# Window-attention scores contracted over the 64 rows of one head, two heads alternating on the two halves of the array

## The chip, the cores and the metric

The program runs on one core of a Trainium2 chip. The metric is the device time of the whole program in microseconds (us); three runs of the kernel before gave 1344.98 to 1346.6, with a median of 1346.16.

## What is computed

Two requests of 256 tokens pass through two layers of an encoder. Each layer adds a token mixer and then a mixture of experts, and the change lies in the mixer's local (window) attention:

```
z = h @ W_in          # columns: c_q, c_kv, k_rope, q_B, k_B, v_B, g_A, g_B
y_A = MLA(c_q, c_kv, k_rope) @ W_oA          # dense latent attention, 8 heads
y_B = window_attention(q_B, k_B, v_B) @ W_oB # 8 query heads of 64, 2 key heads of 64
x = x + (sigmoid(g_A) * y_A + sigmoid(g_B) * y_B) @ W_out

s = einsum(q, k) * 64**-0.5 + bias, masked to |q - k| <= 128
m = max(max(s), sink);  e = exp(s - m);  p = e / (sum(e) + exp(sink - m));  o = p @ v
```

A score is thus a dot product over the 64 numbers of a head. All of this is fp32.

## The kernel before

The 512 tokens of both requests are handled together: T = 512, S = 256 per request, P = 128. Each engine has its own program, and the engines meet at semaphores.

**Operands of the window scores.** The projection leaves queries in `qBT`: plane n // 2 holds heads n and n + 1 (n even), the even one in rows (partitions) 0 to 63, the odd one in rows 64 to 127. The two key heads are copied into `kz` four times: plane [g, 0] has key head g in rows 0 to 63, plane [g, 1] has the same in rows 64 to 127 (ACT at lines 696 and 697, DVE at 957 and 958). The other half of each plane is set to zero by POOL at lines 557 and 558 (semaphore `kz_zero`). A product of both query heads (128 rows) with a zero-padded plane then gives one head's scores.

**The attention loop.** PE runs one loop (lines 1289 to 1356) with n over 16 heads and three steps more: heads 0 to 7 are window heads, 8 to 15 are the latent (MLA) ones. A turn n holds, in this order: for even n from 4, the products with the values of heads n - 4 and n - 3 (lines 1290 to 1304, which run on two halves of the array's columns); the transposes of the probabilities of head n - 2 (lines 1305 to 1315); the scores of head n, 4 matmuls of 256 columns into banks 2 * (n % 2) and 2 * (n % 2) + 1 (lines 1326 to 1341); then a projection for the latent heads (`project`, all into bank 7, each waiting until ACT and DVE have copied the one before). `PROJ_AFTER` says which: projection n - 1 in turns 1 to 6, none in turn 7. In turn 0 two value products follow the scores, in turn 1 two more follow the projection. The scores of turn 0 come ahead of the waits for `cT_act` and `cT_dve` (lines 1343, 1344), the end of copies on ACT and DVE.

**The other engines in the same loop.** DVE in turn n first takes the reciprocal of head n - 1's row sums (line 999, which waits for that head's exponentials), then scales and biases head n's scores into `soft` (line 1010), takes the maxima (1015) and their negatives (1016, semaphore `negmax_ready`), and copies a half of the projection. ACT computes the exponentials of head n (line 778, `exp_done`), and copies transposed probabilities (752), outputs (757) and the other half of the projection (741, 743 and 745). POOL multiplies by the reciprocals (603, `prob_ready`), which PE's transposes wait for.

**Helpers.** Nearly all matmuls are recorded at line 1191 (`mm`), the probability transposes at 1313. An fp32 matmul is recorded as two instructions, each with a weight load of its own.

Of the kernel before, what the change touches and what calls it, by code (L numbers as in the profile page):

```python
# [14 lines left out]
P = 128  # L15
D = 1024
L = 2
S = 256
# [3 lines left out]
H = 8  # L22
NOPE, ROPE, DV = 64, 32, 64
D_CQ, D_C = 384, 256
KVB, HD = 2, 64
# [66 lines left out]
def encoder_kernel(nc, x_prompt, x_sample, rel_bias, w_in, ln_cq, ln_ckv, w_uq, w_ukv, w_oa,  # L92
# [3 lines left out]
    with ctx:  # L96
# [3 lines left out]
        def sem(name):  # L100
            return ctx.enter_context(nc.semaphore(name))
# [132 lines left out]
        qBT = qBT_.rearrange("p (m t) -> p m t", m=4)  # L234
        kz = kz_.rearrange("p (g e t) -> p g e t", g=2, e=2)
        vB = vB_.rearrange("p (c n) -> p c n", c=C)
        cT = cT_.rearrange("p (k t) -> p k t", k=5)
        qh = qk_[:, 0:4 * T].rearrange("p (j e t) -> p j e t", j=2, e=2)
        kh = qk_[:, 4 * T:8 * T].rearrange("p (j e t) -> p j e t", j=2, e=2)
# [53 lines left out]
        bank = [ctx.enter_context(nc.psum_tensor(f"bank{i}", [P, 512], F32)) for i in range(8)]  # L293
# [28 lines left out]
        cT_ps, cT_act, cT_dve = sem("cT_ps"), sem("cT_act"), sem("cT_dve")  # L322
        v_ps, v_done = sem("v_ps"), sem("v_done")
        scores_ps, negmax_ready, exp_done = sem("scores_ps"), sem("negmax_ready"), sem("exp_done")
        probT_ps, probT_done = sem("probT_ps"), sem("probT_done")
        rowinv_ready, prob_ready, kz_zero = sem("rowinv_ready"), sem("prob_ready"), sem("kz_zero")
        o_ps, oT_done = sem("o_ps"), sem("oT_done")
        gain_in = sem("gain_in")
        proj_ps, proj_act, proj_dve = sem("proj_ps"), sem("proj_act"), sem("proj_dve")
# [22 lines left out]
        HEADS = 2 * H  # L352
# [25 lines left out]
        def cT_bank(t):  # L378

            return bank[t if t < 4 else t - 2]  # L380

        def z_bank(t):
            return bank[4 + t % 4]
# [151 lines left out]
        def _(pool):  # L535
# [6 lines left out]
            for l in range(L):  # L542
# [11 lines left out]
                    pool.drain().then_inc(w_in0_low, 1)  # L554
                pool.wait_ge(layer_done, pool.snap(passes_before) * C + C)
                pool.nop(nofuse=True)
                pool.memset(kz[64:128, :, 0, :], 0.0)
                pool.memset(kz[0:64, :, 1, :], 0.0)
                pool.drain().then_inc(kz_zero, 1)

                if l == 0:
                    pool.wait_ge(bias_sb, 1)
# [621 lines left out]
        def _(pe):  # L1184
# [5 lines left out]
            def mm(out, lhsT, rhs, first, last):  # L1190
                return pe.matmul(out, lhsT, rhs, start=first, stop=last)  # L1191

            def mm3(out, a, b, first, last):

                mm(out, a[0], b[1], first, False)
                mm(out, a[1], b[0], False, False)
                return mm(out, a[0], b[0], False, last)
# [13 lines left out]
            for l in range(L):  # L1211
# [4 lines left out]
                for t in range(NZ):  # L1216
# [14 lines left out]
                    b = z_bank(t)  # L1231
                    for k in range(KD):
                        if l == 0 and t < 3 and k == 2:
                            norm_transposes(l, t + 1)
                        if t < 8:
                            w = in_parts[part]
                            tok = slice(t % 4 * P, (t % 4 + 1) * P)
                            m = mm3(b[:, 0:PARTS[part][1]], [h[:, k, tok] for h in hT_in], (w.high[:, k, :], w.low[:, k, :]), k == 0, k == KD - 1)
                        else:
                            w = in_parts[part] if t < NZ_K else k_part  # L1240
                            col = slice(t % 2 * P, (t % 2 + 1) * P)
                            m = mm3(b[:, :], (w.high[:, k, col], w.low[:, k, col]), [h[:, k, :] for h in hT_in], k == 0, k == KD - 1)
# [5 lines left out]
                for t in range(6):  # L1248
                    if t >= 4:
                        pe.wait_ge((cT_act, cT_dve)[t % 2], l * 3 + 2)  # L1250
                    for c in range(C):
                        src = ctok[:, c, t * P:(t + 1) * P] if t < 5 else kr4[:, c, :]
                        m = pe.transpose(cT_bank(t)[:, c * P:(c + 1) * P], src, ident)
                    m.then_inc(cT_ps, 1)
                pe.wait_ge(z_act, l * NZ_OUT + NZ_OUT)
                pe.wait_ge(z_dve, l * NZ_OUT + NZ_OUT)
                pe.wait_ge(kz_zero, l + 1)
                pe.wait_ge(bias_in, (l + 1) * (16 * H))
                ukv = ukv_raw.rearrange("p k (h n) -> p k h n", h=H)

# [21 lines left out]
                def gate_product(j, m):  # L1282

                    w = chunk_parts[j % 2]
                    for k in range(KD):
                        i = 8 + m * KD + k
                        mm3(bank[4 * (j % 2) + 2 + m][:, :], (w.high[:, i, :], w.low[:, i, :]), [h[:, k, :] for h in hT_gate], k == 0, k == KD - 1)

                for n in range(HEADS + 3):
                    if n >= 4 and n % 2 == 0:  # L1290

                        m_ = (n - 4) // 2
                        pe.wait_ge(probT_done, l * HEADS + 2 * m_ + 2)
                        if m_ >= 1:
                            pe.wait_ge(oT_done, l * H + m_)
                        for b in range(2):
                            for k in range(2):
                                for e in range(2):
                                    h = 2 * m_ + e
                                    v = (vB[:, 2 * b + k, (h // 4) * HD:(h // 4 + 1) * HD] if h < H  # L1300
                                         else vA[:, 2 * b + k, (h - H) * DV:(h - H + 1) * DV])
                                    m = mm(bank[6][e * DV:(e + 1) * DV, b * S:(b + 1) * S], v,
                                           probT[:, e, b, k].rearrange("p i q -> p (i q)"), k == 0, k == 1)
                        pe.drain().then_inc(o_ps, 1)
                    if 2 <= n < HEADS + 2:
                        m_ = n - 2
                        pe.wait_ge(prob_ready, l * HEADS + m_ + 1)
                        if m_ >= 1:
                            pe.wait_ge(probT_done, l * HEADS + m_)
                        for b in range(2):  # L1310
                            for i in range(2):
                                for k in range(2):
                                    m = pe.transpose(bank[4 + b][:, (k * 2 + i) * P:(k * 2 + i + 1) * P],  # L1313
                                                     soft[:, m_ % 2, 2 * b + i, k * P:(k + 1) * P], ident)
                        m.then_inc(probT_ps, 1)
                    if n == HEADS + 1:

                        pe.wait_ge(hT_gate_low, l * 2 + 2)
                        pe.wait_ge(chunk0_low, l * 3 + 3)
                        pe.wait_ge(exp_done, l * HEADS + HEADS)  # L1320
                        gate_product(0, 0)
                    if n == HEADS + 2:
                        gate_product(0, 1)
                    if n in PROJ_BEFORE:
                        project(PROJ_BEFORE[n])
                    if n < HEADS:
                        if n >= 2:
                            pe.wait_ge(exp_done, l * HEADS + n - 1)
                        if n >= H:
                            j, e = (n - H) // 2, n % 2  # L1330
                            pe.wait_ge(proj_act, l * 12 + 3 * j + 2 + e)
                            pe.wait_ge(proj_dve, l * 12 + 3 * j + 2 + e)
                        for b in range(2):
                            for i in range(2):
                                q0 = b * S + i * P
                                if n < H:
                                    q, k_ = qBT[:, n // 2, q0:q0 + P], kz[:, n // 4, n % 2, b * S:(b + 1) * S]
                                else:
                                    q, k_ = qh[:, j % 2, e, q0:q0 + P], kh[:, j % 2, e, b * S:(b + 1) * S]
                                m = mm(bank[2 * (n % 2) + i][:, b * S:(b + 1) * S], q, k_, True, True)  # L1340
                        m.then_inc(scores_ps, 1)
                    if n == 0:
                        pe.wait_ge(cT_act, l * 3 + 3)
                        pe.wait_ge(cT_dve, l * 3 + 3)
                        pe.wait_ge(ukv_in, l * 16 + 16)
                        value_rows(0)
                        value_rows(1)
                        pe.wait_ge(wq_built, l + 1)
                        pe.wait_ge(wk_built, l + 1)
                    if n in PROJ_AFTER:  # L1350
                        project(PROJ_AFTER[n])
                    if n == 1:
                        value_rows(2)
                        value_rows(3)
                        pe.drain().then_inc(dense_used, 1)
                        pe.wait_ge(v_done, l * C + C)
                pe.wait_ge(oT_done, l * H + H)

                for j in range(KD):
# [10 lines left out]
                    for m in range(2):  # L1370
                        for k in range(4):
                            i = 4 * m + k
# [62 lines left out]
                for c in range(1, C + 1):  # L1435
                    m = mm(bank[7][:, c * NE:(C + 1) * NE], tri_ones[:, P:2 * P], picks[:, 0:(C + 1 - c) * NE], False, c == C)
# [73 lines left out]
                with pe.Fori(0, n_pass):  # L1510
# [3 lines left out]
                    for k in range(2):  # L1514
                        for c in range(C):
                            m = mm(bank[7][:, 0:PAIRS], at_slot_r[:, k, c, :], token_vals[:, k, c, :], k == 0 and c == 0, k == 1 and c == C - 1)
                    m.then_inc(table_ps, 1)
                    pe.wait_ge(weights_ready, l + 1)
                    for k in range(2):
                        for c in range(C):  # L1520
                            m = mm(bank[6][:, 0:PAIRS], at_slot_r[:, k, c, :].bitcast(F32), one_pair[:, k, c, :], k == 0 and c == 0, k == 1 and c == C - 1)
# [3 lines left out]
                    for r in range(PAIRS):  # L1525
                        i, units = r // 2 - 1, range(4 * (r % 2), 4 * (r % 2) + 4)
# [37 lines left out]
```

## Time and profile before

| | |
|---|---|
| median of three runs | 1346.16 us |
| the profiled execution | 1347.34 us |
| its span in the profile | 1345.5 us |
| mean granted clock of TensorE | 0.976 |
| PE busy / weight loads busy | 92% / 60% of the span |
| DVE / ACT / POOL busy | 40% / 31% / 17% |
| window heads, layer 0 | about 93 to 151 us of the span |
| window heads, layer 1 | about 752 to 810 us of the span |

The span is the time from the first to the last recorded instruction. PE is TensorE's matmuls, PEld its weight loads, DVE VectorE, ACT ScalarE, POOL GpSimd; a q behind a name is that engine's sequencer. In a timeline row the bracket tells how long the engine was idle before it and what ended the idle time. The granted clock is the share of TensorE's full clock of 2.4 GHz.

### The profile page before, as it was taken

The page shows a single profiled execution, that of the slowest core. Times are in us where ns is not written, and L with a number is a line of the kernel's source. Part 1 is how long each engine was busy: PE and PEld are TensorE (multiplying, and loading weights), DVE is VectorE, ACT ScalarE, POOL GpSimd, SP SyncE. Part 2 cuts the span into 40 slices and gives each one's busy share as a digit, 9 for nine tenths or more (in the row PEclk, how much of TensorE's full clock was granted, in tenths as well). Part 3 has the DMA queues.
Part 4 walks back from the last instruction along what each step waited for, and adds up shares of the span by engine and source line. Part 5 has one row for each costly group of instructions (what it writes and reads, how often), then busy time and mean ns, then how long its engine had stood idle before and what let it go on. Part 6 is the DMA issues. An engine that isn't in the chain of part 4 may idle for free.

```text
span 1345.5 us, 15984 instructions
## 1 busy us (share of the span) xinstructions
PE 1239.2 (92%) x5820; PEld 809.1 (60%) x5820; DVE 542.5 (40%) x835; ACT 414.1 (31%) x808; POOL 229.2 (17%) x246
## 2 busy tenths in 40 slices
PE   4998889999996999999999888899999689999997
PEld 4865557777773444444488555577778544445443
DVE  3345552343333233433463464434324513333335
ACT  4415662222221212222252357422222222122222
POOL 1433540000102111110323336200010021111100
PEclk9999999999996999999999999999999889999999
DMA  9503003333326999999912110043333679999992
GB/s 288 191 2 94 1 1 110 94 94 125 143 99 260 417 415 416 416 415 417 374 38 98 46 49 1 7 148 90 87 140 125 235 266 416 416 416 416 416 413 83
DMA packets 119737, 278.47 MB, mean 207 GB/s; under 512 B 13264, under 2 KB 75216, under 8 KB 103280
## 3 DMA queue, kind: packets, MB, share of 16 engines
q1 hardware_dynamic: 111968, 259.01, 50.9%
q0 software_dynamic: 6400, 13.74, 3.1%
q10 hardware_dynamic: 1296, 4.72, 0.9%
q8 instruction: 48, 0.79, 0.2%
q14 instruction: 25, 0.20, 0.1%
HBM read 279.52 MB, written 8.40 MB: 214 GB/s over the span
## 4 chain that ended last, share of the span: by engine, by line
PE 84%; DVE 6%; DMA 3%; ACT 3%; issue 2%; DVEq 1%; POOL 0%; ACTq 0%; SPq 0%; POOLq 0%
PE bank L1191 78%; PE bank L1450 2%; DMA ring<-w_up 2%; PE bank L1313 1%; ACT arena L778 1%; DMA ring<-w_in 1%; DVE small L1015 1%; DVE arena L867 1%; DMA arena<-token_rows,idx 1%; PE bank L1206 1%; PE bank L1490 1%; ACT arena L782 1%; PE bank L1387 1%; DVE arena L1010 0%; DVE small L1019 0%
## 5 line engine op out<-in xcount | busy, mean ns | idle before, releaser
L1191 PE MATMUL bank<-arena 128*64 128x512 f32 (+4 forms) x1410 | 320.2, 518 | 18.0 <-ACTq L753 9.8
L1191 PEld LDWEIGHTS bank<-arena 128*64 128x64 f32 (+2 forms) x1410 | 141.9, 151 | 170.6 <-issue 133.8
L1191 PE MATMUL bank<-ring,arena 128*64 128x512 f32 (+1 forms) x800 | 189.8, 606 | 3.6 <-issue 2.5
L1191 PE MATMUL bank<-y_parts,chosen 128*128 128x512 f32 x512 | 134.1, 405 | 0.2
L1191 PEld LDWEIGHTS bank<-ring,arena 128*64 128x64 f32 (+1 forms) x800 | 60.7, 141 | 119.9 <-issue 119.2
L1144 DVE TENSOR_TENSOR x<-x,bank 128x512 f32<-128x512 f32 x128 | 88.1, 688 | 59.0 <-PE bank L1191 58.8
L1191 PE MATMUL bank<-hT_gate_low,w_chunk_high 128*128 128x512 f32 x256 | 103.8, 406 | 3.5 <-issue 3.1
L1191 PEld LDWEIGHTS bank<-y_parts,chosen 128*128 128x128 f32 x512 | 91.2, 189 | 22.7 <-issue 3.5
L1191 PE MATMUL bank<-hT_gate_high,w_chunk_low 128*128 128x512 f32 x256 | 102.1, 399 | 0.0
L1191 PE MATMUL bank<-hT_gate_high,w_chunk_high 128*128 128x512 f32 x256 | 101.8, 398 | 0.0
L1162 DVE TENSOR_TENSOR arena<-arena,bank 128x256 f32<-128x256 f32 x32 | 13.5, 421 | 204.3 <-ACT arena L835 204.3
L603 POOL TENSOR_TENSOR arena<-arena,small 128x1024 f32<-128x1024 f32 x32 | 61.3, 1915 | 133.9 <-DVE small L999 133.9
L848 ACT ACTIVATE y_parts<-bank,small 128x512 fp32r<-128x512 f32 x64 | 44.0, 687 | 127.9 <-PE bank L1191 127.9
L889 DVE TENSOR_TENSOR w_chunk_low<-ring,w_chunk_high 128x3072 fp32r<-128x3072 f32 x14 | 47.0, 3359 | 83.9 <-ACT w_chunk_high L659 83.9
L1174 DVE SCALAR_TENSOR_TENSOR y_parts<-bank,small,y_parts 128x512 fp32r<-128x512 f32 x64 | 48.1, 751 | 77.1 <-ACT y_parts L848 77.1
L835 ACT ACTIVATE arena<-bank 128x256 f32<-128x256 f32 x32 | 12.3, 384 | 201.9 <-PE bank L1191 201.9
L638 POOL MEMSET arena<- 128x1024 f32 x24 | 22.9, 953 | 258.1 <-PE bank L1450 258.1
L659 ACT ACTIVATE w_chunk_high<-ring 128x3072 fp32r<-128x3072 f32 x14 | 38.8, 2772 | 87.5 <-DMA ring<-w_in 87.3
L1191 PEld LDWEIGHTS bank<-hT_gate_low,w_chunk_high 128*128 128x128 f32 x256 | 48.7, 190 | 21.2 <-issue 10.1
L640 POOL DMA_INDIRECT arena<-token_rows,idx x32 | 32.1, 1003 | 163.9 <-DVE idx L1152 137.3
L1191 PEld LDWEIGHTS bank<-hT_gate_high,w_chunk_high 128*128 128x128 f32 x256 | 48.6, 190 | 11.9
L1191 PEld LDWEIGHTS bank<-hT_gate_high,w_chunk_low 128*128 128x128 f32 x256 | 48.7, 190 | 11.0
(202 smaller groups left out, 1883.5 us busy)
## 6 DMA issues: line engine op xcount, KB each, us to landing
ring<-w_gate SPq DMA_DIRECT2D x32, 1024.0 KB, 14.8
ring<-w_up SPq DMA_DIRECT2D x32, 1024.0 KB, 17.3
ring<-w_down SPq DMA_DIRECT2D x32, 1024.0 KB, 17.2
arena<-w_gate SPq DMA_DIRECT2D x32, 1024.0 KB, 14.8
arena<-w_up SPq DMA_DIRECT2D x32, 1024.0 KB, 17.8
arena<-w_down SPq DMA_DIRECT2D x32, 1024.0 KB, 17.9
ring<-w_in SPq DMA_DIRECT2D x36, 512.0 KB, 6.4
arena<-w_out SPq DMA_DIRECT2D x8, 1024.0 KB, 6.3
```

Of the source, the lines that this page charges most:

```text
L603: pool.tensor_tensor(p_, p_, rowinv[:, n % 2, :].unsqueeze(2).broadcast_to([P, C, S]), ALU.mult).then_inc(prob_ready, 1)
L638: pool.memset(xrows[:, r % 4, :], 0.0)
L640: pool.indirect_dma_start(out=xrows[:, r % 4, :], out_offset=None, in_=token_rows, in_offset=bass.IndirectOffsetOnAxis(ap=idx[:, r:r + 1], ...
L659: act.activation(part.flat_high, part.flat, ACT.Copy).then_inc(w_high, 1)
L778: e = act.activation(soft[:, n % 2, c, :], soft[:, n % 2, c, :], ACT.Exp, bias=negmax[:, n % 2, c:c + 1], scale=1.0, accum_out=rowsum[:, n ...
L848: act.activation(y_parts[r // 2 % 2][:, 0, n, half * 512:(half + 1) * 512], bank[4 + half][:, :], ACT.Copy, scale=w_slot[:, r:r + 1]).then ...
L889: dve.tensor_tensor(part.flat_low, part.flat, part.flat_high, ALU.subtract).then_inc(w_low, 1)
L1144: dve.tensor_tensor(part, part, bank[6 + n % 2][:, :], ALU.add).then_inc(combine_done, 1)
L1162: dve.tensor_tensor(hid[:, n, :], silu[:, n, :], bank[2][:, F:2 * F], ALU.mult).then_inc(hid_done, 1)
L1174: dve.scalar_tensor_tensor(out=y[:, 1, n, cols], in0=bank[4 + half][:, :], scalar=w_slot[:, r:r + 1], in1=y[:, 0, n, cols], op0=ALU.mult, ...
L1191: return pe.matmul(out, lhsT, rhs, start=first, stop=last)
L1450: m = pe.transpose(bank[u][:, k * P:(k + 1) * P], xrows[:, r % 4, at:at + P], ident)
```

## The change

The zeroing of `kz` and its semaphore go. In even turns n below 8, PE issues the scores of heads n and n + 1 together, alternating: each matmul contracts only the 64 rows of its head, in the upper or the lower half of the array, with the halves writing different banks. Turn 0's pair waits for `cT_act` and `cT_dve` first, since the odd head's banks hold transposes up to then. Turns 2, 4 and 6 wait until DVE has read out the pair before. Odd turns below 8 issue no scores. The latent heads are as before.

```diff
-        rowinv_ready, prob_ready, kz_zero = sem("rowinv_ready"), sem("prob_ready"), sem("kz_zero")
+        rowinv_ready, prob_ready = sem("rowinv_ready"), sem("prob_ready")
...
-                pool.memset(kz[64:128, :, 0, :], 0.0)
-                pool.memset(kz[0:64, :, 1, :], 0.0)
-                pool.drain().then_inc(kz_zero, 1)
...
-                pe.wait_ge(kz_zero, l + 1)
...
-                    if n < HEADS:
+                    if n < H and n % 2 == 0:
+
                         if n >= 2:
-                            pe.wait_ge(exp_done, l * HEADS + n - 1)
-                        if n >= H:
-                            j, e = (n - H) // 2, n % 2
-                            pe.wait_ge(proj_act, l * 12 + 3 * j + 2 + e)
-                            pe.wait_ge(proj_dve, l * 12 + 3 * j + 2 + e)
+                            pe.wait_ge(negmax_ready, l * HEADS + n)
+                        else:
+                            pe.wait_ge(cT_act, l * 3 + 3)
+                            pe.wait_ge(cT_dve, l * 3 + 3)
                         for b in range(2):
                             for i in range(2):
                                 q0 = b * S + i * P
-                                if n < H:
-                                    q, k_ = qBT[:, n // 2, q0:q0 + P], kz[:, n // 4, n % 2, b * S:(b + 1) * S]
-                                else:
-                                    q, k_ = qh[:, j % 2, e, q0:q0 + P], kh[:, j % 2, e, b * S:(b + 1) * S]
+                                for e in range(2):
+                                    rows = slice(e * HD, (e + 1) * HD)
+                                    m = mm(bank[2 * e + i][:, b * S:(b + 1) * S], qBT[rows, n // 2, q0:q0 + P],
+                                           kz[rows, n // 4, e, b * S:(b + 1) * S], True, True)
+                                    if b == 1 and i == 1:
+                                        m.then_inc(scores_ps, 1)
+                    if H <= n < HEADS:
+                        j, e = (n - H) // 2, n % 2
+                        pe.wait_ge(exp_done, l * HEADS + n - 1)
+                        pe.wait_ge(proj_act, l * 12 + 3 * j + 2 + e)
+                        pe.wait_ge(proj_dve, l * 12 + 3 * j + 2 + e)
+                        for b in range(2):
+                            for i in range(2):
+                                q0 = b * S + i * P
+                                q, k_ = qh[:, j % 2, e, q0:q0 + P], kh[:, j % 2, e, b * S:(b + 1) * S]
                                 m = mm(bank[2 * (n % 2) + i][:, b * S:(b + 1) * S], q, k_, True, True)
                         m.then_inc(scores_ps, 1)
                     if n == 0:
-                        pe.wait_ge(cT_act, l * 3 + 3)
-                        pe.wait_ge(cT_dve, l * 3 + 3)
                         pe.wait_ge(ukv_in, l * 16 + 16)
```

## Rows read from the trace of the kernel before

**Rows 1.** The page's chain that ended last, by engine.
```profile
PE 84%; DVE 6%; DMA 3%; ACT 3%; issue 2%; DVEq 1%; POOL 0%; ACTq 0%; SPq 0%; POOLq 0%
```

**Rows 2.** Chain of waits in time: start us, us, what; one period.
```profile
115.26 0.51 ACT arena L778
...
117.44 0.60 ACT arena L743
...
122.80 0.24 issue
123.04 1.06 PE bank L1313 x8
124.11 1.74 PE bank L1191 x8
...
125.87 0.69 DVE arena L1010
```

**Rows 3.** Timeline: turns 3 to 5 (start us, us, engine line, what).
```profile
118.08 4.72 PE L1191 MATMUL bank<-arena 128*128 128x512 f32 x22 [0.63 <-ACT arena L743]
...
128.26 1.89 PE L1191 MATMUL bank<-arena 128*128 128x256 f32 x8
...
130.95 0.18 DVE L999 RECIPROCAL small<-small 128x4 f32<-128x4 f32 x1 [1.44 <-ACTq L785]
...
131.16 1.29 DVE L1010 SCALAR_TENSOR_TENSOR arena<-bank,arena 128x512 f32<-128x512 f32 x2
...
131.64 4.72 PE L1191 MATMUL bank<-arena 128*128 128x512 f32 x22 [1.48 <-ACT arena L741]
```

**Rows 4.** Timeline: turns 0 to 2 of layer 0.
```profile
93.67 1.89 PE L1191 MATMUL bank<-arena 128*128 128x256 f32 x8
...
95.98 0.68 DVE L969 COPY arena<-bank 64x512 f32<-64x512 f32 x1
...
96.79 1.29 DVE L1010 SCALAR_TENSOR_TENSOR arena<-bank,arena 128x512 f32<-128x512 f32 x2
96.80 3.67 PE L1191 MATMUL bank<-ring,arena 128*128 128x512 f32 x8 [1.23 <-issue]
...
101.89 0.18 DVE L999 RECIPROCAL small<-small 128x4 f32<-128x4 f32 x1 [2.17 <-ACTq L785]
...
102.23 1.29 DVE L1010 SCALAR_TENSOR_TENSOR arena<-bank,arena 128x512 f32<-128x512 f32 x2 [0.16 <-PE bank L1191]
...
109.45 1.09 PE L1313 MATMUL bank<-cst,arena 128*128 128x128 f32 x8 [2.11 <-ACT arena L730]
```

**Rows 5.** Timeline: turn 8, value products on column halves, transposes, scores.
```profile
146.34 1.95 PE L1191 MATMUL bank<-arena 128*64 128x256 f32 x16 [1.76 <-ACTq L753]
...
148.50 0.86 PEld L1313 LDWEIGHTS bank<-cst,arena 128*128 128x128 f32 x8 [0.67 <-issue]
148.53 1.06 PE L1313 MATMUL bank<-cst,arena 128*128 128x128 f32 x8 [0.24 <-issue]
...
149.43 1.89 PE L1191 MATMUL bank<-arena 128*128 128x256 f32 x8
```

**Rows 6.** Stretches of 4 us: busy us of each engine, PEclk, DMA share, GB/s.
```profile
106.00:110.00 4.00, 1.89 (x9) 0.83 (x8) 0.53 (x2) 3.29 (x11) 1.89 (x1) 1.00 0.29 82
...
202.00:206.00 4.00, 3.06 (x13) 2.68 (x14) 2.04 (x2) 1.84 (x4) 0.89 (x1) 0.69 0.02 4
206.00:210.00 4.00, 4.00 (x17) 3.23 (x16) 0.00 (x0) 0.00 (x0) 0.00 (x0) 0.89 0.00 0
...
860.00:864.00 4.00, 1.99 (x10) 1.89 (x10) 3.11 (x3) 1.91 (x5) 1.96 (x1) 0.78 0.02 4
864.00:868.00 4.00, 4.00 (x15) 3.20 (x14) 0.00 (x0) 0.90 (x2) 0.00 (x0) 0.79 0.00 0
```

**Rows 7.** Timeline of PE at the end of the attention loop, layer 0.
```profile
197.19 1.95 PE L1191 MATMUL bank<-arena 128*64 128x256 f32 x16 [2.20 <-ACTq L753]
199.38 1.06 PE L1313 MATMUL bank<-cst,arena 128*128 128x128 f32 x8 [0.24 <-issue]
202.94 1.48 PE L1313 MATMUL bank<-cst,arena 128*128 128x128 f32 x8 [2.50 <-POOL arena L603]
```

**Rows 8.** The zeroing on POOL, by its first line (line 558 alike).
```profile
L557 POOL MEMSET arena<- x2: 946/946/946, 3.2 to 676.5; 64x1024 f32 x2
```

## The prediction

> **What bounds the kernel now.** I read the page's chain first: 84% of what ended last is PE [rows 1], so the first guess would be that any PE work removed is time gained. The change lies in one stage only, though, the eight window heads of each layer, so I followed the chain of waits there in order of time. It is a closed loop through three engines, and it passes PE only in even turns [rows 2]: the scores of an even head (8 records, 1.74 us) release DVE's line 1010; its maxima release the exponentials on ACT; behind these comes the copy of the projection (117.44), which releases PE [rows 2, 3]. PE then runs 22 records (the next projection and the value products), the transposes and the next even head's scores, and DVE's line 1010 starts 0.02 us after those [rows 2]. Such a period, two heads, takes 13.55 us (118.08 to 131.64) [rows 3].
>
> The odd head's scores are not in it. In turn 5 they start at 128.26 and last 1.89 us, after which PE is idle for 1.48 us until ACT's copy comes; DVE takes them up at 131.16, which is 0.03 us after the end of its reciprocal (130.95 + 0.18) for the head before, and that reciprocal waits for exponentials [rows 3]. So odd scores lie in a hole of PE and end no wait. There is one exception: in turn 1 DVE's line 1010 waits for PE, but only 0.16 us beyond its reciprocal [rows 4].
>
> **The change part by part.** *Zeroing.* Two memsets of 0.95 us go from POOL in each layer, at 3.2 and 676.5 us [rows 8], long before scores at 93.67 [rows 4]. Nothing waits for them; I cost this at 0, as also `kz_zero`. POOL was waiting for other engines around them, so nothing moves if they go.
>
> *New wait of turns 2, 4, 6.* The pair waits for the maxima of head n - 1 instead of the exponentials of head n - 2. These maxima are needed by exponentials, which end ahead of ACT's copy (117.44 for turn 4) [rows 2], and PE's scores start at 124.11 [rows 2]. It never comes last: 0.
>
> *Odd scores taken out of odd turns.* 1.74 us of PE each, four times per layer. They fill holes, so the gain is 0, but for 0.16 us in turn 1. What they leave is a longer hole (below).
>
> *Even turns: a pair in place of one head.* The trace has no matmul on row halves. The lower bound is perfect overlap of the two heads: 1.74 us, as now, so 0. The upper bound is none: 16 records in 3.5 us. The nearest row is the value products, 16 records of 256 columns on the two column halves: they take 1.95 us [rows 5], not 16 x 0.22 = 3.5, so halves do overlap in fp32 on this array, and next to full-array work there is 0.24 us of PE idle ("issue") behind them [rows 2, 5, 7]. In the 22 records of [rows 3], six are projection records of 512 columns, which at twice the 0.22 us of a 256-column record's length are 2.6 us; 4.72 - 2.6 = 2.1 is left for the value products, so the entry costs some 0.2 too. I take the pair like them: 0.24 + 1.95 = 2.19 us, which is 0.45 more than 1.74, on the path in turns 2, 4 and 6 of both layers: 6 x 0.45 = **2.7 us**. The exit's 0.24 falls before a projection, ahead of the hole: 0.
>
> *Turn 0.* Today head 0's scores run at 93.67, under DVE's four copies, and DVE goes on with line 1010 at 96.79, right behind the last copy (95.98 + 0.68) [rows 4]. The pair now waits for those copies, so it can't start before 96.80, and DVE sits idle for its 1.95 us (PE is idle before, so no entry cost). Head 0's softmax comes 1.95 us later, the reciprocal of 101.89 too, and head 1's start at 102.23 gets back the 0.16: 1.8 us. The value products are queued behind the pair, but they have a hole of 2.11 us ahead of 109.45 [rows 4]. Everything up to those transposes hangs on head 1's exponentials, so 2 layers x 1.8 = **3.6 us**.
>
> *The clock.* PE's holes grow by the scores no longer in them. Turn 3: 0.63 + 1.74 = 2.4 us; turn 5: 1.48 + 1.74 = 3.2 [rows 3]; turn 7: 1.76 + 1.74 = 3.5 [rows 5]; before turn 0's scores: 1.23 + 1.74 = 3.0; before turn 2's transposes: 2.11 + 1.8 - 0.45 = 3.5 [rows 4]. Today the granted clock stays at 1.00 in this stage, with holes up to 2.1 us (106 to 110 us) [rows 6]. At the end of the loop a hole of 2.50 us, with only 1.06 us of work between it and the hole behind the products, is followed by the lower level, 1.2 GHz of 2.4 [rows 7]: 0.69 and 0.89 in two stretches, which is (0.31 + 0.11) x 4 = 1.7 us of full-clock time lost. Layer 1 lost (0.22 + 0.21) x 4 = 1.7 the same way [rows 6]. The 2.20 us hole ahead of 197.19 brought no fall [rows 7]. So four holes per layer are longer than one that was followed by a fall. Bounds: no fall at all, 0; a fall at all ten holes at full price, 17 us. I take three falls per layer (a fall seems to depend on more than the hole's length) at 1.3 us, since part of the slow stretch lies under the rest of a hole or over work off the path: 6 x 1.3 = **7.8 us**. Gains are excluded here, as the clock of the stage is full now.
>
> **Sum.** 2.7 + 3.6 + 7.8 = 14.1 us. Behind the loop the layer is PE-bound and starts later by as much; the DMA share of the chain is 3% [rows 1], and the weights' buffers come free with the same work. The profiled execution took 1347.34 us: 1361.4. It stands 1.2 above the median of 1346.16, so the median becomes **1360.3**.
>
> **Rivals.** *The clock holds* (chance 0.18). Only the waits remain: 6.3 us, 1352.5. For it: 2.1 and 2.2 us did no harm. Against: 3.2 and 3.5 are far beyond.
>
> *The halves do not overlap* (0.12): the change doesn't do what it says. The even head's last matmul then ends about 3.0 us after the first start. Turn 0 costs 3.0 - 0.16 = 2.9, twice 5.8; the others 3.0 + 0.24 - 1.74 = 1.5, six times 9. Holes shrink again by 1.5, so one fall per layer stays: 2.6. Together 17.4: 1363.6. The column halves speak against it [rows 5].
>
> *A half's weight load is not hidden* (0.07). A load of 128 columns takes 0.107 us (0.86 / 8) [rows 5]. Hidden, 8 records of scores take 1.89 us [rows 5]; if in each half load and matmul alternated, it would be 8 x (0.107 + 0.22) = 2.6 us for the pair, 0.8 more: 8 x 0.8 = 6.4, with four falls instead of six: 6.3 + 6.4 + 5.2 = 17.9, 1364.1. The Trainium skill ("TensorE: Matmul & The Clock Gate", Part 3) says that a load overlaps running matmuls only where their row groups differ; here the full-array scores contradict it, since load and matmul share all rows and still take 1.89 us rather than 2.6, and no row shows it for halves.
>
> *Faster: odd scores were holding the loop* (0.05). The place is DVE's line 1010 in odd turns; it decides if that instruction starts more than 0.2 us behind its reciprocal. Then eight times 1.74 us would go, less 6.3: 7.6 us gained, 1338.6. The trace has 0.03 us in turn 5 and 0.16 in turn 1 [rows 3, 4], so this is nearly excluded.
>
> *The delay is swallowed* (0.06) by a transfer or a later wait: about 1347. Against it: 3% of DMA in the chain.
>
> **How the numbers follow.** The forecast has 0.52; its own range is 1354.5 to 1367. Two in ten are left out by 1350.5 to 1370: the low end holds the clock rival, the high end all ten falls at full price (6.3 + 17 = 23.3 over 1346.2). A measurement of this kernel tells about 0.2%, 2.7 us, from no change. Faster by more: 0.05. Within: 0.07, the swallowed case and a little of the clock rival. Slower: 0.88.
>
> **What would show it.** Right: DVE's line 1010 of head 0 at about 98.8 instead of 96.79; the pairs' 16 records in about 1.95 us; periods of 14.0 us or, after a fall, 15 instead of 13.55; holes of 3 us in turns 5 and 7, and PEclk below 1.00 in the 4 us behind some of them. Wrong: pairs of 2.6 or 3.5 us; PEclk 1.00 throughout; or a period shorter than 13.55 us, which would mean that odd scores did end a wait.

## The result and the profile after

The changed kernel takes 1362.42 us in the median of four runs (1358.49 to 1366.9); the kernel before, run beside it, 1345.62 (1344.98 to 1346.6). The ratio is 1.0123, with a 95% interval of 1.0105 to 1.0141: slower by 1.2%. The forecast was 1360.3, in a range of 1350.5 to 1370. The profiled execution took 1358.49 us with a span of 1356.6, 11.1 us longer than the span of before; it is the fastest of its four runs. The runs of the changed kernel spread over 8.4 us, those of before over 1.6; but the kernel before, run more often beside the experiments, spread over 5.2 us (17 runs), 7.3 (22) and 6.4 (9), so the spreads tell little.

In the changed kernel all lines stand 3 or 4 lower: `mm` is line 1188, the transposes 1309, DVE's scores 1007, the reciprocal 996, the exponentials 775.

The chain of waits of the changed kernel in layer 0, in order of time (start us, us, what), turn 0, turn 2 and turn 4 with what releases them:

```profile
94.72 2.14 DVEq L967
...
96.99 3.80 PE bank L1188 x16
100.80 0.67 DVE arena L1007
...
113.43 1.09 PE bank L1309 x8
114.52 1.98 PE bank L1188 x16
116.50 0.67 DVE arena L1007
...
121.61 0.60 ACT arena L740
...
122.25 6.34 PE bank L1188 x22
...
128.84 1.06 PE bank L1309 x8
129.90 1.98 PE bank L1188 x16
```

These answer to [rows 2, 4]. The loop is the same, PE in even turns and nothing of the odd ones. The pair's 16 records take 1.98 us where 8 took 1.74 [rows 2], so the two heads do overlap. In turn 0 the pair waits for the end of DVE's copies and then takes 3.80 us, since the clock is at its lower level. The 22 records of 122.25 take 6.34 us instead of 4.72, for the same reason, and the period with them (122.25 to the next such records at 137.62) takes 15.37 us where it was 13.56 [rows 3].

The timeline of PE in the changed kernel shows the holes (in brackets):

```profile
96.99 3.78 PE L1188 MATMUL bank<-arena 64*128 64x256 f32 x16 [3.01 <-DVEq L967]
...
113.43 1.09 PE L1309 MATMUL bank<-cst,arena 128*128 128x128 f32 x8 [3.42 <-ACT arena L727]
...
122.25 6.34 PE L1188 MATMUL bank<-arena 128*128 128x512 f32 x22 [2.15 <-ACT arena L740]
...
137.62 4.72 PE L1188 MATMUL bank<-arena 128*128 128x512 f32 x22 [3.01 <-ACT arena L738]
...
152.51 3.39 PE L1188 MATMUL bank<-arena 128*64 128x256 f32 x16 [3.29 <-ACTq L750]
```

The forecast had 3.0, 3.5, 2.4, 3.2 and 3.5 us for these five. A fall of the clock shows in the records behind a hole: three of the five have one (3.80 us for the pair, 6.34 for the 22 records, 3.39 where the 16 products took 1.95 before). The holes of 3.42 and 3.01 us, ahead of 113.43 and 137.62, have none. In layer 1 all five are followed by one; behind the hole of 3.67 us it comes after the transposes:

```profile
760.08 3.48 PE L1188 MATMUL bank<-arena 64*128 64x256 f32 x16 [3.01 <-DVEq L967]
...
776.16 1.09 PE L1309 MATMUL bank<-cst,arena 128*128 128x128 f32 x8 [3.67 <-ACT arena L727]
777.19 6.41 PE L1188 MATMUL bank<-arena 64*128 64x256 f32 x22
...
786.50 6.37 PE L1188 MATMUL bank<-arena 128*128 128x512 f32 x22 [2.03 <-ACT arena L740]
...
801.91 6.14 PE L1188 MATMUL bank<-arena 128*128 128x512 f32 x22 [3.01 <-ACT arena L738]
...
818.22 3.48 PE L1188 MATMUL bank<-arena 128*64 128x256 f32 x16 [3.29 <-ACTq L750]
```

So eight of ten holes were followed by a fall, and their length does not tell which: 2.03 and 2.15 us were, 3.42 and one of 3.01 were not. And the clock, over the window heads of each layer, before and after (columns as in [rows 6]; the whole stretch is one row):

```profile
92.00:160.00 68.00, 57.15 (x268) 35.92 (x268) 39.90 (x68) 37.15 (x107) 23.23 (x14) 1.00 0.18 47
752.00:830.00 78.00, 67.28 (x308) 42.44 (x308) 44.56 (x77) 45.77 (x133) 31.68 (x18) 1.00 0.15 41
```

```profile
92.00:160.00 68.00, 51.72 (x242) 30.02 (x243) 35.04 (x62) 33.25 (x93) 19.35 (x12) 0.90 0.18 47
752.00:830.00 78.00, 60.12 (x271) 35.02 (x270) 39.48 (x69) 38.54 (x107) 23.84 (x21) 0.89 0.15 41
```

The granted clock was 1.00 in both stretches and is 0.90 and 0.89 now.

### The profile page after: what moved, and what is told of

It is laid out like the page before. It is cut to its first block, busy times and chain, and to the rows that moved or that the text cites. A ratio compares the mean times of both kernels' runs of the same rounds, so it can differ in the third digit from the quotient of the medians.

```text
span 1356.6 us, 15976 instructions
## 1 busy us (share of the span) xinstructions
PE 1240.2 (91%) x5820; PEld 802.5 (59%) x5820; DVE 540.2 (40%) x835; ACT 414.2 (31%) x808; POOL 225.4 (17%) x242
## 3 DMA queue, kind: packets, MB, share of 16 engines
q10 hardware_dynamic: 1296, 4.72, 0.9%
## 4 chain that ended last, share of the span: by engine, by line
PE 84%; DVE 5%; ACT 3%; DMA 3%; issue 2%; DVEq 2%; ACTq 1%; SPq 0%; POOLq 0%
PE bank L1188 78%; PE bank L1455 2%; DMA ring<-w_up 2%; PE bank L1309 2%; ACT arena L775 1%; DVE small L1012 1%; ACT arena L779 1%; DMA ring<-w_in 1%; DVE arena L864 1%; DMA arena<-token_rows,idx 1%; PE bank L1495 1%; PE bank L1203 1%; PE bank L1392 1%; DVE arena L1007 0%; DVEq L1011 0%
## 5 line engine op out<-in xcount | busy, mean ns | idle before, releaser
L1188 PE MATMUL bank<-arena 128*64 128x512 f32 (+5 forms) x1410 | 322.3, 540 | 33.0 <-ACTq L750 12.9
L1188 PEld LDWEIGHTS bank<-arena 128*64 128x64 f32 (+3 forms) x1410 | 136.8, 159 | 192.0 <-issue 149.6
```

## The experiments

Ratios are to the kernel before on the same chip, with their 95% intervals in brackets. "Window clock" is the granted clock of 92 to 160 and of 752 to 830 us.

**e1: turn 0's wait alone.** The kernel before with the waits moved.

```diff
+                        if n == 0:
+                            pe.wait_ge(cT_act, l * 3 + 3)
+                            pe.wait_ge(cT_dve, l * 3 + 3)
                         if n >= 2:
                             pe.wait_ge(exp_done, l * HEADS + n - 1)
...
                     if n == 0:
-                        pe.wait_ge(cT_act, l * 3 + 3)
-                        pe.wait_ge(cT_dve, l * 3 + 3)
```

> The kernel before with one edit: turn 0's scores wait for the cT copies, as in the change; zero-padded keys and one head per turn stay. My theory (the delay of turn 0 is 1.8 us per layer on the path, falls of the clock come on top where holes grow): plus 3.6 us, and plus up to 3 more if the hole of 3.0 us ahead of the scores is followed by a fall; 1349.5 to 1353. Rival (turn 0's wait is swallowed, all of the loss is in the pairs): 1346.

Measured: 1352.28 us, ratio 1.0052 [1.0035, 1.0068], or 7 us (4.7 to 9.2); window clock 0.97 and 0.98. The timeline of e1:

```profile
96.40 2.71 PE L1191 MATMUL bank<-arena 128*128 128x256 f32 x8 [3.01 <-DVEq L970]
98.91 4.58 PE L1191 MATMUL bank<-ring,arena 128*128 128x512 f32 x8
```

The hole of 3.01 us is there with padded keys too, and the eight value records behind it take 4.58 us instead of 3.67 [rows 4]. So the wait and its fall stand without any row halves. The rival of a swallowed delay falls.

**e2: turn 0 given back.** Heads 0 and 1 are issued one per turn as before, each on its 64 rows, pairs in turns 2, 4 and 6.

```diff
-                    if n < H and n % 2 == 0:
+                    if n < 2:
+                        rows = slice(n * HD, (n + 1) * HD)
...
+                    if 2 <= n < H and n % 2 == 0:
+                        pe.wait_ge(negmax_ready, l * HEADS + n)
```

> The changed kernel with turn 0 given back: head 0's scores ahead of the cT waits, head 1's in turn 1, each on its 64 rows alone; the pairs of turns 2, 4 and 6 stay. My theory: the pairs cost 0.24 us each on the path (1.4 us in all) and the holes of turns 3, 5 and 7 bring three or so falls per layer at 1.5 us: 1352 to 1357. Rival without the clock: 1347.6. Rival that the loss lies in turn 0: 1346.

Measured: 1352.00 us, 1.0044 [1.0029, 1.0060], 5.9 us; window clock 0.95 and 0.91. The loss is thus not turn 0's alone, nor is it what 1.4 us of pairs would give. Its trace has falls behind the holes of turns 3 and 7 in both layers and of turn 5 in layer 1. It has one more in layer 1, behind a hole of only 1.04 us with head 0's half-row scores ahead of it, where the kernel before has 1.23 us behind full-row scores and no fall (3.67 us [rows 4]):

```profile
756.40 5.37 PE L1188 MATMUL bank<-ring,arena 128*128 128x512 f32 x8 [1.04 <-issue]
```

**e3: the holes filled.** The changed kernel with four unused matmuls in every hole.

```diff
+                def filler(banks):
+                    for b in range(2):
+                        for i in range(2):
+                            q0 = b * S + i * P
+                            mm(bank[banks[i]][:, b * S:(b + 1) * S], qBT[:, 0, q0:q0 + P], qBT[:, 1, b * S:(b + 1) * S], True, True)
...
                         else:
+                            filler((0, 1))
                             pe.wait_ge(cT_act, l * 3 + 3)
...
+                    if n in (3, 5, 7):
+                        if n >= 5:
+                            pe.wait_ge(oT_done, l * H + (n - 3) // 2)
+                        filler((6, 6))
...
                         value_rows(3)
+                        pe.wait_ge(v_done, l * C + 2)
+                        filler((5, 5))
```

> The changed kernel with four idle matmuls of 256 columns (results unused, into banks 0 and 1, 5 or 6) in each of the five holes of a layer, so that PE is about as busy as before while every wait of the change stays. My theory: the granted clock stays full in the window stage, only the waits remain, 3.6 + 1.4 = 5.0 us: 1351, and the runs agree as closely as those of before. Rival (the loss is the pairs and waits themselves, the clock is a side show): 1360 to 1362.

Measured: 1351.47 us, 1.0043 [1.0028, 1.0058], 5.8 us; window clock:

```profile
92.00:160.00 68.00, 58.15 (x288) 36.79 (x288) 37.95 (x64) 33.86 (x96) 20.62 (x13) 0.97 0.19 47
752.00:830.00 78.00, 66.86 (x348) 42.70 (x347) 42.95 (x73) 42.61 (x119) 29.89 (x26) 1.00 0.16 41
```

This settles that the holes cost time by the clock: 40 unused matmuls were added (5 holes, 4 each, 2 layers), no wait was taken away, and the kernel got faster by 1.0123 - 1.0043 = 0.8% of 1345.6, 10.8 us, give or take 3 by the two intervals. The eight runs spread over 5.4 us, as closely as the 17 of the kernel before beside them (5.2). In layer 0 one fall is left, behind the shortened hole before turn 2 (in layer 1 a hole of 2.14 us at the same place has none):

```profile
112.21 1.30 PE L1315 MATMUL bank<-cst,arena 128*128 128x128 f32 x8 [2.15 <-ACT arena L727]
113.44 6.20 PE L1188 MATMUL bank<-arena 64*128 64x256 f32 x22
```

**e5: both together.** e2 with the filler of turns 3, 5 and 7.

> The changed kernel with turn 0 given back (as e2_turn0_single) and idle full-array matmuls in the holes of turns 3, 5 and 7 (as e3_filled). My theory: only the pairs' 0.24 us remain, 6 x 0.24 = 1.4 us: 1347. Rival (the holes matter little, the pairs themselves cost): 1352 as e2_turn0_single.

Measured: 1347.15 us, 0.9999 [0.9989, 1.0009]; window clock 1.00 and 0.98. The pairs by themselves are not to be told from nothing: 1.4 us is 0.1%, at the edge of the interval. (The 0.98 is the fall behind 1.04 us of e2, here too in layer 1 alone.) Against e2 the filler brought 0.45%, 6 us. In its trace the pairs still take 1.98 us.

**e4: the heads of a pair in sequence.**

```diff
-                        for b in range(2):
-                            for i in range(2):
-                                q0 = b * S + i * P
-                                for e in range(2):
-                                    rows = slice(e * HD, (e + 1) * HD)
+                        for e in range(2):
+                            rows = slice(e * HD, (e + 1) * HD)
+                            for b in range(2):
+                                for i in range(2):
+                                    q0 = b * S + i * P
```

> The changed kernel with the two heads of a pair one after the other (all four matmuls of the even head, then the odd head's four) instead of alternating. My theory: a half's own matmuls take 1.75 us, so the even head's scores come as early as before, the odd head's fill 1.7 us of the hole, and turn 0's 3.6 us and its falls remain: pairs of 3.5 us, 1350 to 1355. If row halves also overlap across the two blocks of four, or alternation is what costs little, the pair stays near 2 us and the time near 1362.

Measured: 1358.64 us, 1.0098 [1.0081, 1.0114]. I had expected 1350 to 1355, so my theory missed something. The waits did nearly as forecast: in the chain the even head's scores take 1.93 to 1.94 us (forecast 1.75), and the hole of turn 5 shrank to 2.04 us from 3.01. The pair takes some 2.95 us, not 3.5 (20 records with the pair in them take 4.88 us here and 3.91 in the changed kernel, where the pair takes 1.98), so the second block of four overlaps the first in part. What differed was turn 0:

```profile
97.17 5.62 PE L1188 MATMUL bank<-arena 64*128 64x256 f32 x16 [3.00 <-DVEq L967]
102.72 4.95 PE L1188 MATMUL bank<-ring,arena 128*128 128x512 f32 x8
```

PE was busy without a gap from 97.17 us on, and the clock stayed low until the full-row records behind the pair had run for some us (0.50 from 100 to 104 us, 0.84 from 104 to 108). That led to a question for the next two runs: does work on half of the array lift the clock less?

**e12: the same sequence with padded keys,** all 128 rows in every matmul, zeroing and its wait restored.

```diff
-                            rows = slice(e * HD, (e + 1) * HD)
+                            rows = slice(0, P)
```

> e4_in_sequence with zero-padded keys, so each head's scores use all 128 rows; order and waits as in e4_in_sequence. If work on half of the array is what kept the clock low there, this takes turn 0's 3.6 us and a fall per layer as e1_turn0_wait, 1350 to 1353. If order and waits were the cause, 1358 as e4_in_sequence.

Measured: 1352.90 us, 1.0038 [1.0023, 1.0053], against 1.0098 [1.0081, 1.0114] for e4, which differs in the rows and the zeroing alone. The stretches of turn 0 in layer 1, e4 first, then e12 (the column before the last two is the clock):

```profile
758.00:762.00 4.00, 1.76 (x6) 1.49 (x8) 2.03 (x3) 0.00 (x0) 0.00 (x0) 0.83 0.01 4
762.00:766.00 4.00, 4.00 (x13) 2.89 (x12) 2.27 (x4) 0.00 (x0) 0.00 (x0) 0.50 0.00 0
766.00:770.00 4.00, 4.00 (x6) 1.50 (x5) 1.75 (x5) 2.68 (x9) 0.99 (x1) 0.50 0.00 0
```

```profile
758.00:762.00 4.00, 1.79 (x6) 1.49 (x7) 2.01 (x3) 0.00 (x0) 0.00 (x0) 0.85 0.00 0
762.00:766.00 4.00, 4.00 (x14) 3.13 (x13) 2.49 (x4) 0.00 (x0) 0.00 (x0) 0.72 0.00 0
766.00:770.00 4.00, 4.00 (x11) 1.76 (x10) 1.75 (x6) 3.17 (x10) 1.21 (x1) 1.00 0.00 0
```

Both are fully busy from 762; with full rows the clock comes back, with one half at a time it does not in these stretches. Layer 0 shows the same (100 to 104 us: 0.50 against 0.75).

**e6: the filler on half of the rows.** e3 with `qBT[0:64, ...]` for both operands.

> As e3_filled, but the idle matmuls contract only rows 0 to 63, so they keep PE as busy for as long but use half of the array. In the profiled execution of e4_in_sequence the clock stayed at the lower level for 10.2 us although PE ran without a gap from 97.17 us, on one half of the array at a time. Theory that work on half of the array holds or lifts the clock less than full work: falls come back, 1354 to 1362. Rival that only busy time counts: as e3_filled, 1351.5.

Measured: 1355.01 us, 1.0060 [1.0043, 1.0077]; window clock 0.97 and 0.98. Against e3's 1.0043 [1.0028, 1.0058] the intervals overlap, so whether half-array filler is worse remains open; it is far better than none (1.0123). The traces point to worse: behind half-row filler, holes of 1.96 and 1.94 us before turn 2's transposes are followed by a fall in both layers (the transposes take 1.97 us instead of 1.09), where e3 has a fall in one layer of two.

**e9, e10, e11: long fillers,** one run each: ahead of turn 0's waits, 40 unused matmuls per layer on all rows, 40 on one half, or 80 alternating.

> The changed kernel with 40 idle matmuls of 256 columns over all 128 rows (results unused) ahead of turn 0's waits, 17.5 us of PE work per layer. A measurement of the clock, not of time. Theory that the granted clock follows how much of the array works: 1.00 throughout this stretch. It comes back in about 17.5 - 3 = 14 us per layer.

> As e9_long_full, but the idle matmuls contract rows 0 to 63 alone. Theory (half of the array counts less): the clock falls to the lower level inside the stretch or stays there, so that 40 matmuls take up to 35 us instead of 17.5. Rival (only busy time counts): 1.00 throughout and the time of e9_long_full.

> As e9_long_full, but each idle matmul is replaced by a pair on the upper and the lower rows, alternating, into two banks (80 matmuls). If the halves overlap as in the change's pairs they take 17.5 us as the 40 full ones do, at clock 1.00; if overlap is partial in a longer stream, 20 us or more. If they do not overlap: 35 us.

Measured: 1392.03, 1390.75 and 1385.39 us in one run each. The first records of each, in the same order; they hold the filler and the 16 records of the pair behind it (40 matmuls are 80 records):

```profile
93.69 19.36 PE L1188 MATMUL bank<-arena 128*128 128x256 f32 x96
```

```profile
94.74 19.26 PE L1188 MATMUL bank<-arena 64*128 64x256 f32 x96
```

```profile
93.79 19.26 PE L1188 MATMUL bank<-arena 64*128 64x256 f32 x176
```

The clock was 1.00 from 96 to 120 us in all three. So the rival won in e10: one half at work for 17 us holds a full clock. Together with e4 and e12: work on one half held the clock but did not lift it. Why is open. And in e11 the 160 filler records and the pair take as long as 80 and the pair in e9: the overlap of two halves is complete, 19.26 / 176 = 0.11 us a record against (19.36 - 1.98) / 80 = 0.22.

**e7: the value products behind the scores.** The chain showed what to move: in turns 4 and 6 the products of two earlier heads stand between ACT's copy and the next scores. This is the kernel before, padded keys and all, with the block moved.

```diff
-                    if n >= 4 and n % 2 == 0:
+                    if n >= H and n % 2 == 0:
+                        value_products(n)
...
+                    if n in (4, 6):
+                        value_products(n)
                     if n == 0:
```

(The new call stands behind the scores. ACT waits for `o_ps` ahead of its copies of the probabilities in these turns, and copies the output after the projection.)

> The kernel before (padded keys, one head per turn) with the value products of turns 4 and 6 behind the scores instead of ahead of the transposes, and ACT's copies moved to match. My theory of the loop (value products lie on the path from ACT's projection copy to DVE's line of the next even head): DVE starts 2.4 us earlier in turns 4 and 6, then PE becomes the bound of the hole, so 1.2 us less per period, four to six times: 1338 to 1342. If PE's total of work in the stage bounded it: 1345.6.

Measured: 1341.38 us, 0.9963 [0.9949, 0.9976], 5 us faster; window clock 1.00 and 1.00. The chain in layer 0 from turn 4 to turn 6 is now all PE:

```profile
118.01 2.84 PE bank L1197 x6
120.86 0.87 PE bank L1322 x8
121.73 3.61 PE bank L1197 x24
...
125.58 1.96 PE bank L1197 x4
127.53 0.87 PE bank L1322 x8
128.41 4.30 PE bank L1197 x14
132.71 0.87 PE bank L1322 x8
```

**e8: e7 with the pairs** of turns 2, 4 and 6.

> As e7_late_products, with the change's pairs in turns 2, 4 and 6 and turn 0 as before. With the products moved, PE has no hole in turns 5 and 7 left unless odd scores go, so here the pairs could pay: theory: period bound by DVE and ACT, 0.3 to 0.9 us shorter than e7's less 0.24 for the pair, and holes under 2 us so few falls: 1337 to 1342. If falls of the clock come back in turns 3 and 7: 1342 to 1346.

Measured: 1344.24 us, 0.9985 [0.9970, 0.9999]; window clock 0.95 and 0.96. By their intervals e7 and e8 touch, but e7's median is 2.9 us lower, on the same chip. My theory was wrong in that the pairs would shorten the period: from turn 4's transposes to turn 6's it is 11.9 us in both (e7: 120.86 to 132.71 in the chain above; e8: 122.84 to 134.75), where it was 13.6 before. In e8 the chain between these goes through ACT again, its copy behind the products, the exponentials and the projection copy; PE has a hole (1.15 us ahead of 131.90, and 2.15 in turn 3), and the falls are back, the one behind turn 3 among them (4.54 us for six records that take 2.84 below):

```profile
131.26 0.60 ACT arena L738
...
131.90 2.84 PE bank L1194 x6
134.75 0.87 PE bank L1318 x8
135.62 1.98 PE bank L1194 x16
```

## Why the prediction was right

*The loop.* Right as put: the chain after passes PE in the same places, and odd scores end no wait. The rival on the faster side, that they did, is out: the periods grew.

*Zeroing and the new wait: 0.* Nothing in the chain or the holes answers to them; no run tested them alone.

*The pair: 2.7 us forecast.* Too high. It takes 1.98, not 2.19 us, so 0.24 more than 1.74 and 1.4 us in six. I had added an entry of 0.24 that lies in the 1.98 already. The Trainium skill ("TensorEngine Tiling (Array Packing)", Key Properties) says that a change of tiling mode drains TensorE; the trace agrees, with 0.17 us of weight loads idle ahead of the pair and 0.33 behind it, where the loads of one full-row head follow those of the transposes without a gap. The rivals of no overlap (3.5 us) and of unhidden weight loads (2.6 us) are out by the same row. The latter was the Trainium skill's rule ("TensorE: Matmul & The Clock Gate", Part 3), and here neither the full array nor a half bears it out.

*Turn 0: 3.6 us.* e1 has 7 us, with falls at 0.97 and 0.98 of the clock. Those are (0.03 x 68 + 0.02 x 78) = 3.6 us of full-clock time, which leaves 3.4. That is rough: e1's interval is 4.7 to 9.2 us, and the clock is that of one execution. The sign "DVE's line of head 0 at about 98.8" failed: it starts at 100.78, since the pair itself runs at the lower level.

*The clock: 7.8 us.* The largest term was the right one and, by the trace, too small. Filling the holes gave back 10.8 us (e3), give or take 3, so that 7.8 is not out by time alone. But the profiled execution has 0.10 x 68 + 0.11 x 78 = 15.4 us of full-clock time lost, where I had 10.2 (six falls of 1.7). There were eight falls instead of six, of 15.4 / 8 = 1.9 us each. Where they would come I did not foresee. I named four holes per layer that were longer than 2.50 us and took three falls; the fifth, turn 3's (2.15 and 2.03 us), was followed by one in both layers, and two of the named four in layer 0 by none. In turn 0 the low level lasted through the whole pair of layer 0, at a price above 1.3. What decides whether a hole is followed by a fall, the runs do not show.

*Behind the stage.* I wrote that the layer starts later by as much. It does not quite. Turn 8's transposes are later by 7.6 us in layer 0 (148.53 to 156.14), the merge that starts at 224.74 before only by 4.9 (in layer 1 by 14.3, 807.61 to 821.94, and by 11.5, 883.82 to 895.32):

```profile
229.60 17.04 PE bank L1188 x72
```

Of the 2.7 us given back, 1.5 are in turn 8, where DVE's small line 1021 took 2.17 us before and its like 0.68 after:

```profile
151.36 1.29 DVE L1019 TENSOR_REDUCE small<-bank 128x2 f32<-128x512 f32 x2 [0.77 <-PE bank L1191]
152.51 2.35 POOL L614 TENSOR_TENSOR w_chunk_low<-ring,w_chunk_high 128x1024 fp32r<-128x1024 f32 x1
...
152.72 2.17 DVE L1021 TENSOR_SCALAR small<-small 128x4 f32<-128x4 f32 x1
```

```profile
158.70 2.35 POOL L611 TENSOR_TENSOR w_chunk_low<-ring,w_chunk_high 128x1024 fp32r<-128x1024 f32 x1
...
160.39 0.68 DVE L1018 TENSOR_SCALAR small<-small 128x4 f32<-128x4 f32 x1
```

Both end 0.02 to 0.03 us behind POOL's instruction. The Trainium skill ("SBUF — State Buffer", Terms) says that VectorE and GpSimd lock a shared port for a whole instruction; the rows agree. The later start met less of POOL's work. This was read from the traces, not tested by a run. Another 1.2 us come back at the end of the loop, where the 40 records behind the last transposes took 8.66 us before (from 204.42), partly at the lower level, and take 7.46 now (from 210.49). The fall there came earlier, over the products at 203.40 (3.08 us instead of 1.95).

The filler's gain is cut down in the same way. In e3's trace the merge of layer 0 starts at 229.73 us, no earlier than the 229.60 above (its window heads began 0.6 us later), and the two profiled executions lie only 5.0 us apart in span (the changed kernel's is the fastest of four, e3's the slowest of eight). The 10.8 us are a difference of medians, of which this one pair of traces shows half. In e1's trace, too, layer 0's delay (151.08 instead of 148.53 at turn 8) is gone when layer 1's last transposes before the loop start (752.13, before 752.27).

The mechanism was right, but that the sum came so near is partly luck, since its errors cancel: it had 1.3 us too much for the pairs and left out some 2.8 us per layer that come back, against a clock term that was too small, with falls in other places than I had them. The three terms shown add up to 15.6, which agrees with the total within the intervals.

| | forecast | shown |
|---|---|---|
| pairs, turns 2, 4, 6 | 2.7 | 1.4 in the traces, 0 +- 1.4 (e5) |
| turn 0's wait | 3.6 | some 3.4, without its falls (e1) |
| clock | 7.8 | 10.8 +- 3 (e3) |
| total against the median before | 14.1 | 16.8 |

## What to carry to other kernels

Work that fills a hole on TensorE may cost nothing and hold the clock up: before taking it out, add its length to the hole and look at what follows holes of about that length in the same trace. Take this as a risk and not as a rule, since holes of 3.42 us passed here without a fall and some of 2.03 did not. Twice the throughput of a step is worth only what of that step is in the chain; here moving a step out of the chain (e7) gave 5 us, where halving one beside it lost 17. An operation taken to a later wait (turn 0) is paid where its reader stood right behind it, and with it the hole that opens ahead of it (e1).

## What the runs showed of the hardware

- Two halves of the rows, alternating and writing different banks, overlap fully in fp32: 176 records of 256 columns in 19.26 us (e11), where 80 full ones and the pair of 16 took 19.36 (e9).
- In sequence, matmuls on one half held a full clock for 17 us (e10) but did not bring it back from the lower level, where full ones did (e4, e12), at 0.6% of the kernel's time. Nor did they always protect a short hole: behind half-row scores a hole of 1.04 us was followed by a fall in one layer of two (e2, e5).
- The length of a hole alone does not tell whether a fall follows. It did behind 2.03 and 2.15 us (the changed kernel, and e3) and not behind 2.11 and 2.20 before [rows 4, 7], nor behind 3.42 and 3.01 us in layer 0 of the changed kernel, while 3.67 and 3.01 us at the same places in layer 1 were followed by one.
